# Delta-key and delta-query SiLU, gate products and two roundings at later places of a static plan

### What does this kernel compute?

```python
hn = rms_norm(h, ln_w[layer])
proj = hn @ w_in[layer]                      # one projection, split into the groups below
(aq, ak, av, ag, iq, ik, iw, dq, dk, dv, dz, db, da) = jnp.split(proj, split_points, axis=-1)
...
o_a = dsa_sparse_attention(q_a, k_a, v_a, q_i, k_i, w_i).reshape(B, L, ATT_WIDTH)
o_a = o_a * jax.nn.silu(ag)                  # the gate products
qkv = jax.nn.silu(causal_depthwise_conv(jnp.concatenate([dq, dk, dv], axis=-1), dn_conv_w[layer]))
cq, ck, cv = jnp.split(qkv, [DN_WIDTH, 2 * DN_WIDTH], axis=-1)
q_d, k_d = l2_norm_f32(cq), l2_norm_f32(ck)  # per head of 128
...
o_d = chunk_gated_delta_rule(q_d, k_d, v_d, beta, g)
o_d = rms_norm(o_d, dn_norm_w[layer]) * jax.nn.silu(dz)
h = h + jnp.concatenate([o_a, o_d], axis=-1) @ w_out[layer]
```

### Which lines change?

The SiLU of the delta keys stood behind the query group's last unit and pair step; it now stands behind the first pair step of the value group. The SiLU of the delta queries stood ahead of the gate group; it now stands behind that group's first pair step, just ahead of the first query transposes (`dQ`, 0). The gate products of tiles 0 and 1 move from behind the chunk-1 key products to behind the chunk-2 keys, those of 2 and 3 from behind the chunk-2 key products to behind the chunk-3 keys. The roundings `mixC` 2 and 3 move from ahead of a burst of three quarters to behind it and behind step `N` 1.

```diff
             if (g, n) != ("ag", 3):
                 pair(first + n, g if n == 3 else None)
                 plan.append(("second_lo", plan_unit()))
+            if n == 0 and g != "dq":
+                plan.append(("silu", {"dv": "dk", "ag": "dq"}[g]))
             seek(g, n)
             if g == "ag":
                 plan.append(("dQ", n))
-        if g != "ag":
-            plan.append(("silu", before))
     plan.extend([("kk", 0), ("silu", "dv"), ("units",)])
...
-    plan.extend([("kk", 1), ("pack", 0, 2), ("keep", 0), ("gated", 0), ("gated", 1)])
+    plan.extend([("kk", 1), ("pack", 0, 2), ("keep", 0)])
     piece(2)
-    plan.extend([("dK", 2), ("dec", 2), ("keep", 1)])
+    plan.extend([("dK", 2), ("dec", 2), ("keep", 1), ("gated", 0), ("gated", 1)])
     piece(2)
-    plan.extend([("kk", 2), ("pack", 2, 3), ("gated", 2), ("gated", 3)])
+    plan.extend([("kk", 2), ("pack", 2, 3)])
     piece(2)
-    plan.extend([("dK", 3), ("dec", 3), ("keep", 2)])
+    plan.extend([("dK", 3), ("dec", 3), ("keep", 2), ("gated", 2), ("gated", 3)])
     piece(2)
     plan.extend([("kk", 3), ("dz_table",), ("pack", 3, 4), ("mixC", 0)])
     piece()
     plan.append(("mixC", 1))
     piece()
-    plan.extend([("mixC", 2), ("mixC", 3), ("keep", 3)])
+    plan.append(("keep", 3))
     piece(3)
     for i in range(1, 4):
         plan.append(("N", i))
         if i == 1:
-            plan.extend([("dV", 0), ("dV", 1), ("vB", 0), ("vB", 1)])
+            plan.extend([("mixC", 2), ("mixC", 3), ("dV", 0), ("dV", 1), ("vB", 0), ("vB", 1)])
```

### What did one profiled run look like?

One profiled execution on the slowest core, in us unless ns is written; L12 is line 12 of the kernel. 1 busy time (PEld: TensorE's weight loads), 2 busy tenths in 40 slices (PEclk: granted clock), 3 DMA queues, 4 the chain that ended last, 5 costly groups with the idle time before them and its releaser, 6 DMA issues.

```text
span 386.7 us, 7761 instructions
## 1 busy us (share of the span) xinstructions
PE 369.8 (96%) x2954; PEld 296.1 (77%) x2954; DVE 248.9 (64%) x548; ACT 188.0 (49%) x370; POOL 202.2 (52%) x175
## 2 busy tenths in 40 slices
PE   8899999999999999999999999999899888999996
PEld 8589776688877777777677777888787666899874
DVE  1824244899998987899997658778972243145422
ACT  5844454744446225433844494487468123444410
POOL 2558333279097634565666666777668651202520
PEclk9999999999999999999989999999999999999999
DMA  8662411113213231121121222122111630000022
GB/s 266 194 203 69 150 56 56 54 54 93 72 55 110 57 106 58 54 56 54 54 66 52 65 82 68 54 79 86 54 56 45 248 99 3 2 2 2 27 83 108
DMA packets 17205, 30.48 MB, mean 79 GB/s; under 512 B 3545, under 2 KB 3857, under 8 KB 17169
## 3 DMA queue, kind: packets, MB, share of 16 engines
q1 hardware_dynamic: 17168, 29.99, 24.9%
HBM read 27.89 MB, written 2.10 MB: 78 GB/s over the span
## 4 chain that ended last, share of the span: by engine, by line
PE 62%; DVE 21%; issue 6%; ACT 5%; POOL 3%; DMA 2%; SPq 1%; ACTq 0%; DVEq 0%; POOLq 0%
PE bank L670 37%; PE bank L689 6%; DVE arena L1310 3%; PE bank L779 3%; PE bank L633 3%; DVE arena L1392 3%; DVE small L1309 3%; PE bank L796 2%; PE bank L760 2%; DVE arena L1330 2%; POOL rstd L1562 2%; DMA arena<-in_x 2%; PE bank L927 2%; DVE arena L1390 1%; ACT arena L990 1%
## 5 line engine op out<-in xcount | busy, mean ns | idle before, releaser
L1556 POOL TENSOR_TENSOR w_lo<-w_raw,w_hi 128x512 fp32r<-128x512 f32 (+1 forms) x89 | 120.8, 1380 | 68.9 <-ACT w_hi L985 68.6
L990 ACT ACTIVATE arena<-bank 128x512 f32<-128x512 f32 (+4 forms) x91 | 45.6, 538 | 85.6 <-PE bank L633 35.7
L670 PE MATMUL bank<-in_hi,w_hi 128*128 128x512 f32 (+2 forms) x168 | 66.2, 394 | 0.9 <-ACT arena L990 0.6
L670 PE MATMUL bank<-w_hi,in_hi 128*128 128x512 f32 x160 | 65.3, 408 | 1.4 <-ACT gate L990 0.7
L670 PE MATMUL bank<-in_lo,w_hi 128*128 128x512 f32 (+2 forms) x168 | 64.1, 382 | 0.1
L670 PE MATMUL bank<-in_hi,w_lo 128*128 128x512 f32 (+2 forms) x168 | 64.2, 382 | 0.0
L670 PE MATMUL bank<-w_hi,in_lo 128*128 128x512 f32 x160 | 62.5, 391 | 0.0
L670 PE MATMUL bank<-w_lo,in_hi 128*128 128x512 f32 x160 | 62.4, 390 | 0.0
L1643 POOL TENSOR_SCALAR arena<-arena,small 128x128 f32<-128x128 f32 (+3 forms) x32 | 35.2, 1111 | 49.6 <-DVE small L1375 49.6
L985 ACT ACTIVATE w_hi<-w_raw 128x1024 fp32r<-128x1024 f32 (+1 forms) x45 | 47.0, 1049 | 16.3 <-PE bank L670 12.1
L1392 DVE SCALAR_TENSOR_TENSOR arena<-arena,cols 128x512 f32<-128x512 f32 x36 | 41.9, 1164 | 1.3
(11 more groups left out here) (191 smaller groups left out, 552.8 us busy)
## 6 DMA issues: line engine op xcount, KB each, us to landing
w_raw<-in_w_in SPq DMA_DIRECT2D x36, 512.0 KB, 3.6
arena<-in_x SPq DMA_DIRECT2D x8, 512.0 KB, 4.9
w_raw<-in_w_out SPq DMA_DIRECT2D x8, 512.0 KB, 3.8
out<-arena SPq DMA_DIRECT2D x8, 256.0 KB, 2.0
w_raw<-in_w_in SPq DMA_DIRECT2D x1, 288.0 KB, 6.7
consts<-constants SPq DMA_DIRECT2D x1, 144.0 KB, 4.0
dnw<-in_dn_norm_w SPq DMA_DIRECT2D x1, 64.0 KB, 5.4
gate<-constants SPq DMA_DIRECT2D x1, 48.0 KB, 5.9
```

The source lines that it names most:

```text
L670: ins = nc.tensor.matmul(dst, a, b, start=(k == k_tiles(name)[0] and m == 0), stop=(k == k_tiles(name)[-1] and m == 2))
L990: nc.scalar.activation(dst, at_bank(key)[:, :] if src is None else src, func, **kw).then_inc(free(key), 1)
L1556: nc.gpsimd.tensor_tensor(w_lo[:, u % SPLIT_RING, c], w_raw[:, u % RAW_RING, c], w_hi[:, u % SPLIT_RING, c].bitcast(F32), ALU.subtract).th ...
```

### What were the times without the change?

| | |
|---|---|
| median of 3 runs | 387.18 us (385.89 to 388.64) |
| the profiled execution, its span | 388.46 us, 386.7 us |
| TensorE busy | 369.8 us (96%) |
| VectorE, ScalarE, GpSimd busy | 248.9, 188.0, 202.2 us |
| TensorE's share of the chain that ended last | 62% (VectorE 21%, ScalarE 5%) |
| TensorE's projection products (L670) waiting for the dz evacuation | 0.7 us, once |
| granted clock, 176 to 195, 195 to 215, 215 to 280 us | 0.99, 0.93, 1.00 |

### What was predicted before the run?

TensorE, busy 369.8 of 386.7 us and working strictly in plan order, was taken to set the end. Terms +4.9 +1.3 −1.0 −1.2 −0.7 = +3.3 gave about 390.6 us, 8 in 10 between 387.4 and 393.4.

### What happened to the run time?

New time over old: 1.0149, so slower.

The changed kernel takes 394.14 us (median of 6 runs, 391.29 to 398.72), the kernel before, run beside it, 386.22 us (6 runs, 385.89 to 388.64). The ratio is 1.0149, 95% interval 1.0109 to 1.0188. The profiled execution of the changed kernel is the fastest of the six, 391.29 us, with a span of 389.6 us against 386.7; the one of the kernel before, 388.46 us, is near the slow end of its runs.

A forecast was written before the change was run, and what follows sets the result against it.

The forecast's parts named there:

- this wait: At the first query transposes: TensorE waits some 4.9 us for the late query SiLU, where it waited for nothing.
- The clock behind the wait: In the burst behind TensorE's new wait: 1.3 us added for a lower granted clock, as after an earlier wait.
- The wins: Savings on TensorE's waits taken off the forecast: 1.0 us key SiLU, 1.2 gate products, 0.7 roundings.
- Gate products: Moved off the chunk-2 keys' path, they free the wait of 1.2 us on VectorE: −1.2 us.
- Roundings: Two roundings put behind the first burst bring the dz evacuation 1.1 us forward, against a wait of 0.7: −0.7 us.
- Key SiLU: TensorE's wait of 1.3 us behind the key SiLU goes; counted as 1 us won.
- the block: Load, SiLU and split, 4.5 us on ScalarE, ahead of the next copies of transposed probabilities, which TensorE reaches earlier.

### Why was the prediction right about the direction and short in size?

**The outcome.** The prediction was 390.6 us, slower by 3.3 us, with 387.4 to 393.4 as its range and within 1% as the likelier side (0.52, against 0.43 for slower). It measured 394.14 us against 386.22, a ratio of 1.0149 (1.0109 to 1.0188). The median itself lies above the range; the ratio on the 387.18 us from which the forecast started gives 392.95, inside it. The direction was right, and the side that was called likelier was not the one that came.

**The main cause.** The query SiLU was put behind the first pair step of the gate group and directly ahead of the transposes that read it. TensorE takes its steps in a fixed order, so it stood still for 5.0 us: the last exponential ended at 232.3 us, the table load took 1.28, the four SiLU 2.19, and the transposes started at 235.87. With this move alone the kernel takes 395.33 us beside 386.58, ratio 1.022 (1.0183 to 1.0258). With everything but this move it takes as long as before to within half a per cent, ratio 1.0009 (0.9974 to 1.0044). With the SiLU left late and the transposes moved one unit later, it does so too, ratio 0.9997 (0.9955 to 1.0039); the medians over all runs of these two stand 1.6 us over before. So the SiLU's lateness and the work on ScalarE cost 0.4% at most by the ratio; the consumer that comes too early costs the rest.

The prediction read this wait off the rows of the kernel before: 4.9 us forecast, 4.96 traced. The Trainium skill ("ScalarE: Activation LUTs", section "What ACT_TABLE_LOAD costs") gives a load of some 1283 ns and, with a drain, some 2.66 us for each switch to another set. The load agrees with the trace's 1.28 us; the rest does not show here, as the first SiLU started at 233.63 us, 1.31 us after the exponentials' end, and the measurement decides.

**The clock behind the wait.** The prediction added 1.3 us for a slower clock behind the wait, after an earlier wait of the same kernel. The burst of 24 products behind the wait took 6.86 us in one trace of the changed kernel, 6.81 in another, and 6.28 with the query SiLU moved alone, for 5.47 undisturbed, and the four transposes 1.11 for 0.66. From the first to the third gate unit it took 25.87 us for 19.01, 6.86 more, of which 4.96 are the wait: the clock cost 1.9 us for a forecast of 1.3 (1.3 in the trace with the query SiLU alone). The granted clock was 0.80 of 2.4 GHz from 237 to 244 us, and TensorE had been busy 2.04 of the 7 us before that. With TensorE kept busy in the wait by products of ones it stayed at 1.00, the burst took 5.47 us and the stretch 24.03. The Trainium skill ("TensorE: Matmul & The Clock Gate", section "What's actually happening") says that the slow clock is the default and activity releases it; by that rule the filler keeps the clock up, and the trace agrees. The kernel with the filler was no faster as a whole (ratio 1.0212 against 1.0173), so what the clock costs at the end was not shown, only what it costs in the stretch.

**The wins are the step that failed**, the gate products above all. The prediction took off 2.9 us: 1.0 for the key SiLU, 1.2 for the gate products, 0.7 for the roundings. In the kernel with all three and without the query SiLU they are worth nothing (ratio 1.0009), and the last two alone nothing either (1.0009, 0.9977 to 1.0042). In the trace of the changed kernel, up to the second inversion product, the parts are +6.86 us for the wait and the clock, −1.20 for the key SiLU, +0.36 for the gate products and −0.93 for the roundings, 5.09 together. The prediction had +6.2, −1.0, −1.2 and −0.7, or 3.3. Most of the shortfall is the gate products, 1.56 us, and the clock, 0.66.

- Gate products (forecast −1.2, traced +0.36): the wait of 1.2 us that the chunk-3 key transposes had on VectorE did go. But the gate products of tiles 2 and 3 (1.28 us on VectorE) now stand between the chunk-3 key reduction and the last packing, which the first inversion product reads. VectorE came to that reduction 1.30 us earlier and then needed 8.30 us instead of 6.64 up to the first inversion product, which waited 0.2 us for it and now waits 1.97. From the third gate unit to that product it takes 50.15 us, before 49.79. The prediction counted one wait on VectorE without following VectorE to the next one.
- Roundings: the wait of 0.7 us for the dz evacuation went, and from the first to the second inversion product it takes 5.0 us instead of 5.9 in the traces of the changed kernel. It was 5.0 us too with the query transposes one unit later. With the query SiLU put back and with the wait filled, both with the same edit, it was 6.5 and 6.6 us: there the granted clock fell to 0.52 and 0.55 behind the inversion product's wait, and the eight transposes took 1.97 and 1.80 us for 1.09. So the gain can be lost to the clock, and it does not show in the time.
- Key SiLU: the block of load, SiLU and rounding of weights stands before the copies of transposed probabilities as it did, only one pair step later. The wait of 1.29 us came back as 1.42; the prediction had named the block but took off 1.0 us all the same. That win hangs on the clock: in the two traces of the changed kernel and the one with the filled wait the unit behind the wait took 5.67 us (6.42 before), and in the first of these 1.2 us was won. In the other two kernels that have this edit (query SiLU put back; transposes one unit later) it took 7.26 and 7.34 us, and 0.4 and 1.9 us were lost against before over the same stretch (38.4 and 39.8 us for 38.0, from the first value unit to the first gate unit).

**What stays open.** The trace of the changed kernel is 2.9 us longer than that of before, while the runs differ by 5.8 us by the ratio (1.5% of 386.2) and by 7.9 between the medians. Part of this is which executions were traced: the trace of before belongs to one of 388.46 us, 2.2 over its median, and the trace of the changed kernel to its fastest, 391.29 us, 2.9 under its median. The same long trace of before makes the query SiLU alone look like 7.1 us, where the runs give 8.5. Inside the traces, the changed kernel stands 5.1 us behind at the second inversion product, and five gaps between inversion products that the profile calls issue sum to 2.53 us there and to 4.78 in the trace of before, which leaves the 2.9. A second trace of the changed kernel had 3.48, so they vary by execution; what makes them is not settled. The granted clock varies too: its mean over an execution was 0.979 to 0.991 in the six runs of the changed kernel and 0.990 to 1.000 in 19 of the kernel before. Why it falls behind one short wait and not behind the same wait in another execution is not settled either.

### What carries over to other kernels?

On an engine that works a static list in order, look at the step right behind the one that is moved: a producer moved late is free only if its first consumer moves with it. Here moving that consumer one unit later took the loss away. A wait that disappears behind a busy engine counts as won only after the next wait on that engine has been read, and a wait of TensorE is to be priced with the slower clock that the burst behind it can get, here 1.3 to 1.9 us on a wait of 5.0.

### What did the runs show of the hardware that was not expected?

- The same wait of 1.4 us was followed by a burst of 5.67 us in three traces and of 7.26 and 7.34 in two. Behind a wait of 1.95 to 1.97 us the granted clock was 1.00 in the changed kernel and 0.52 and 0.55 in two others. Whether the clock falls after so short a wait is not given by its length alone.
- The gaps between the small inversion products that are put down to issue changed from execution to execution: in two traces of one kernel the five sum to 2.53 and 3.48 us, in another kernel a single one was 2.51.
